# Order of shift sums, squares and rescaled chunks around three unscaled products in a two-block float32 transformer

### What does this kernel compute?

```python
def rms_norm(x, gain):
    return x * lax.rsqrt(jnp.mean(x * x, axis=-1, keepdims=True) + EPS) * gain

def swiglu(h, w_in, w_out):
    a, b = jnp.split(h @ w_in, 2, axis=-1)
    return (jax.nn.silu(a) * b) @ w_out

def sandwich(x, mod, g_pre, g_post, fn):
    shift, scale, gate = mod
    h = rms_norm(x, g_pre) * (1.0 + scale[:, None]) + shift[:, None]
    return x + gate[:, None] * rms_norm(fn(h), g_post)

def first_block(x, c, ...):          # D = 1024, 512 tokens, all float32
    for layer in range(2):           # mixer: pool and HGRN2, then dilated attention
        x = sandwich(x, modulation(c, ada_w[layer, 0], ...), ..., mixer)
        x = sandwich(x, modulation(c, ada_w[layer, 1], ...), ..., ffn)
    return x                         # a second block of two layers follows, not touched
```

### What does the change do?

- In front of the first product TensorE now makes the shift columns as well and waits until ScalarE has copied them (`wb_ok`). The three filler matmuls become one ahead of the columns and two behind them. ScalarE does both copies (`shift_out(0)`) before its first chunk.
- The squares of x go through the two buffers of `sq` in place of the eight of `squared`. From the third on, ScalarE waits for a sum of TensorE before it writes one. TensorE takes the sums two at a time, at c = 2, 3, 5 and 6, in place of three and five at c = 3 and 5.
- `part(1, 5)` moves from behind `shift_rows(1)` to a place ahead of `root_rows`.
- The small Silu activation that follows the root on ScalarE in the feed-forward sublayers is gone.
- ScalarE copies the second shift rows after the first rescaled chunk, directly ahead of the shift columns, and several splits and chunks change places.
- VectorE makes the low part of a chunk directly behind its scaled chunk, where it had made the low part of chunk c - 1 behind scaled chunk c. The products and tile rescalings change places with them.

```diff
--- before.py
+++ after.py
@@ -247,7 +247,6 @@
         minus_spl = small[:, 16:20]
         spare = small[:, 60:61]
         moved_by = small[:, 48:52]
-        squared = sb("squared", [P, DC, T], F32, sc0 - 16384)
         mmax = small[:, 20:24]
         rinv8 = small[:, 40:48]
         top8 = small[:, 32:40]
@@ -895,11 +894,6 @@
                                        start=True, stop=True)
                     mm.then_inc(s.wb_mm, 1)
 
-                def square_sums(first, last):
-                    for k in range(first, last):
-                        pe.wait_ge(s.sq_ok, n.up(s.sq_ok))
-                        chunk_sums(B4, squared[:, k, :], k == 0, k == DC - 1).then_inc(s.ss_mm, 1)
-
                 def part(which, c):
                     for t in range(2):
                         at, slot = c * 256 + t * P, slots[which]
@@ -913,25 +907,23 @@
                 pe.wait_ge(s.sh_ok, n.up(s.sh_ok))
                 pe.wait_ge(s.wlo_ok, n.up(s.wlo_ok))
                 shift_rows(0)
-                keep_busy(3, banks[3])
+                keep_busy(1, banks[3])
+                shift_columns(0)
+                keep_busy(2, banks[3])
+                pe.wait_ge(s.wb_ok, cols0 + 1)
                 for c in range(DC):
-                    if c == 3:
-                        pe.wait_ge(s.wb_ok, cols0 + 1)
-                        square_sums(0, 3)
+                    for k in {2: (0, 1), 3: (2, 3), 5: (4, 5), 6: (6, 7)}.get(c, ()):
+                        feature_sum(k)
                     if c == DC - 1:
+                        part(1, 5)
                         root_rows()
                     pe.wait_ge(s.h_ok, h0 + c + 1)
                     part(0, c)
-                    if c == 0:
-                        shift_columns(0)
                     if c == 1:
                         pe.wait_ge(s.wlo_ok, n.up(s.wlo_ok))
-                    if c == 5:
-                        square_sums(3, DC)
                     if 1 <= c <= 5:
                         part(1, c - 1)
                 shift_rows(1)
-                part(1, 5)
                 part(1, 6)
                 shift_columns(1)
                 part(1, 7)
@@ -1706,36 +1698,33 @@
             def load_root():
                 act.activation(spare, eps_rms, ACT.Sqrt)
 
-            def shift_rows_out(which):
+            def shift_out(which):
 
                 act.wait_ge(s.ws_mm, n.up(s.ws_mm))
                 act.activation(tmp[0:2, which, 0:256], B4[0:2, 0:256], ACT.Copy).then_inc(s.ws_cp, 1)
-
-            def shift_out(which):
-
                 act.wait_ge(s.wb_mm, n.up(s.wb_mm))
                 act.activation(moved_by[:, 2 * which:2 * which + 2], B4[:, 256:258], ACT.Copy).then_inc(s.wb_ok, 1)
 
-            def unscaled(ls, banks, then=None):
-
+            def unscaled(ls, banks):
+
+                def square(c):
+                    if c >= 2:
+                        act.wait_ge(s.ss_mm, n.up(s.ss_mm))
+                    act.activation(sq[:, c % 2, :], x[:, c, :], ACT.Square).then_inc(s.sq_ok, 1)
+
+                shift_out(0)
                 for c in range(DC):
                     act.wait_ge(s.x_ok, n.up(s.x_ok))
+                    if c == DC - 1:
+                        square(c)
                     scale = mods[:, ls, 8 + c:9 + c]
                     if c < 2:
                         act.activation(banks[c][:, :], x[:, c, :], ACT.Identity, scale=scale)
+                    act.activation(hhi[:, c, :], x[:, c, :], ACT.Identity, scale=scale).then_inc(s.hi_ok, 1)
                     if c < DC - 1:
-                        act.activation(hhi[:, c, :], x[:, c, :], ACT.Identity, scale=scale).then_inc(s.hi_ok, 1)
-                    act.activation(squared[:, c, :], x[:, c, :], ACT.Square).then_inc(s.sq_ok, 1)
-                    if c == DC - 1:
-                        act.activation(hhi[:, c, :], x[:, c, :], ACT.Identity, scale=scale).then_inc(s.hi_ok, 1)
-                    if c == 0:
-                        shift_rows_out(0)
-                    if c == 2:
-                        shift_out(0)
-                act.wait_ge(s.ss_mm, n.up(s.ss_mm, DC))
+                        square(c)
+                act.wait_ge(s.ss_mm, n.up(s.ss_mm, 2))
                 root(1.0 / D, eps_rms)
-                if then is not None:
-                    act.activation(spare, eps_rms, then)
                 act.wait_ge(s.rr_mm, 2 * ls + 1)
                 act.activation(rstd[:, :], B7[:, :], ACT.Copy).then_inc(s.r2_ok, 1)
 
@@ -1913,19 +1902,19 @@
                     .then_inc(s.sa_ok, 1)
 
             def ffn(ls):
-                unscaled(ls, [LB[(tile[0] + t) % 4] for t in (1, 2)], ACT.Silu)
+                unscaled(ls, [LB[(tile[0] + t) % 4] for t in (1, 2)])
                 read_ = 7 * (ls - 1)
                 act.wait_ge(s.mm, n.up(s.mm, 2))
                 split_next()
                 silu_unscaled(tile[0], 0, ls)
-                shift_rows_out(1)
                 rescaled(ls, (0,), read_)
                 shift_out(1)
-                rescaled(ls, (1, 2), read_)
+                rescaled(ls, (1,), read_)
                 act.wait_ge(s.mm, n.up(s.mm, 2))
+                silu_unscaled(tile[0], 1, ls)
+                rescaled(ls, (2, 3), read_)
                 split_next()
-                silu_unscaled(tile[0], 1, ls)
-                rescaled(ls, (3, 4, 5, 6, 7), read_)
+                rescaled(ls, (4, 5, 6, 7), read_)
                 tile[0] += 4
                 swiglu_in(FF_PARTS[0] - 2)
                 read(8, 1, ACT.Copy, lambda k: m[:, k, :])
@@ -2057,14 +2046,12 @@
                 act.wait_ge(s.tile_mm, 2)
                 split_next()
                 tile_out(0)
-                shift_rows_out(1)
                 rescaled(2, (0,), 7)
+                shift_out(1)
                 tile_out(1)
-                shift_out(1)
-                rescaled(2, (1, 2), 7)
+                rescaled(2, (1, 2, 3), 7)
                 act.wait_ge(s.tile_mm, 4)
                 split_next()
-                rescaled(2, (3,), 7)
                 tile_out(2)
                 rescaled(2, (4, 5), 7)
                 tile_out(3)
@@ -2692,21 +2679,17 @@
                 rescaled(1)
                 scaled_chunk(ls, 0)
                 product(0)
+                low(0)
                 scaled_chunk(ls, 1)
-                low(0)
-                scaled_chunk(ls, 2)
-                low(1)
                 rescaled(2)
                 rescaled(3)
-                scaled_chunk(ls, 3)
+                low(1)
+                scaled_chunk(ls, 2)
+                product(1)
                 low(2)
-                scaled_chunk(ls, 4)
-                low(3)
-                product(1)
-                for c in range(5, DC):
+                for c in range(3, DC):
                     scaled_chunk(ls, c)
-                    low(c - 1)
-                low(DC - 1)
+                    low(c)
                 v.wait_ge(s.ev_d, n.at(s.ev_d) + 4)
                 for j in range(2):
                     split_chunk(sq[:, j, :], hidden(j), s.y_ok)
@@ -2801,15 +2784,11 @@
                     rescale(LB[t][:, :])
 
                 rescaled(0)
-                rescaled(1)
                 for c in range(DC):
                     scaled_chunk(ls, c)
-                    if c:
-                        low_part(c - 1, (B5, B6), mods[:, ls, c - 1:c])
-                    if c == 2:
-                        rescaled(2)
-                        rescaled(3)
-                low_part(DC - 1, (B5, B6), mods[:, ls, DC - 1:DC])
+                    if c in (0, 2, 3):
+                        rescaled({0: 1, 2: 2, 3: 3}[c])
+                    low_part(c, (B5, B6), mods[:, ls, c:c + 1])
                 v.wait_ge(s.h_ok, n.at(s.h_ok))
                 chain(v.memset(dvt[:, :, 64:P], 1.0))
                 chain(v.memset(mrn[:, :].bitcast(F32), 0.0))
```

### Where does the old version spend its time?

The page is one execution under the profiler, slowest core; times in us unless marked ns, Lnnn a source line. Parts: engine busy times, 40 slices in busy tenths (PEclk is TensorE's granted clock), DMA queues, the critical chain, the costliest instruction groups (busy, mean ns, idle before and its releaser), DMA issues.

```text
span 2814.1 us, 35829 instructions
## 1 busy us (share of the span) xinstructions
PE 2723.7 (97%) x14090; PEld 2230.1 (79%) x14090; DVE 1186.9 (42%) x1915; ACT 936.8 (33%) x1305; POOL 921.2 (33%) x221
## 2 busy tenths in 40 slices
PE   8998999999999999999999999999998999999997
PEld 7887788888788877888877778888876777888886
DVE  6556444253522225101259733614433563361542
ACT  3353422222533334222244524212234543421222
POOL 2220244443332223344432123444432112344441
PEclk9999999999999999999999999999999999999999
DMA  7520334443222212233221012222221111222221
GB/s 302 187 113 37 127 134 164 180 164 120 86 68 70 80 46 75 93 101 103 76 89 69 31 53 102 93 97 97 93 80 49 42 46 54 103 90 100 94 96 54
DMA packets 44173, 271.43 MB, mean 96 GB/s; under 512 B 5087, under 2 KB 8695, under 8 KB 15896
## 3 DMA queue, kind: packets, MB, share of 16 engines
q1 hardware_dynamic: 40032, 266.23, 26.9%
q10 hardware_dynamic: 4024, 3.54, 0.6%
HBM read 267.62 MB, written 2.13 MB: 96 GB/s over the span
## 4 chain that ended last, share of the span: by engine, by line
PE 68%; issue 23%; POOL 4%; DVE 3%; ACT 1%; POOLq 0%; DVEq 0%; ACTq 0%
PE lin L709 19%; PE lin L710 19%; PE lin L711 19%; POOL wlo L674 4%; PE bank L1216 2%; PE lin L1196 2%; PE bank L843 1%; PE bank L1208 1%; PE bank L868 1%; PE bank L1495 0%; PE bank L1372 0%; PE lin L851 0%; DVE tmp L2900 0%; PE bank L1352 0%; PE bank L1183 0%
## 5 line engine op out<-in xcount | busy, mean ns | idle before, releaser
L674 POOL TENSOR_TENSOR wlo<-raw,whi 128x2048 fp32r<-128x2048 f32 (+3 forms) x213 | 920.8, 4323 | 1854.2 <-ACT whi L1667 1854.2
L709 PE MATMUL lin<-hhi,whi 128*128 128x512 f32 x1976 | 782.6, 396 | 11.5 <-DVE hlo L2416 2.6
L711 PE MATMUL lin<-hhi,wlo 128*128 128x512 f32 x1976 | 770.5, 390 | 0.0
L710 PE MATMUL lin<-hlo,whi 128*128 128x512 f32 x1976 | 770.2, 390 | 0.0
L1667 ACT ACTIVATE whi<-raw 128x2048 fp32r<-128x2048 f32 (+3 forms) x213 | 384.2, 1804 | 963.9 <-PE lin L711 900.8
L709 PEld LDWEIGHTS lin<-hhi,whi 128*128 128x128 f32 x1976 | 371.5, 188 | 101.2 <-issue 10.2
L709 PE MATMUL lin<-ghi,whi 128*128 128x512 f32 x1120 | 441.1, 394 | 3.0 <-DVE sq L2856 1.2
L710 PE MATMUL lin<-glo,whi 128*128 128x512 f32 x1120 | 437.0, 390 | 0.0
L711 PE MATMUL lin<-ghi,wlo 128*128 128x512 f32 x1120 | 436.6, 390 | 0.0
L711 PEld LDWEIGHTS lin<-hhi,wlo 128*128 128x128 f32 x1976 | 371.3, 188 | 78.8
L710 PEld LDWEIGHTS lin<-hlo,whi 128*128 128x128 f32 x1976 | 371.7, 188 | 74.8 <-issue 1.2
(11 more groups left out here) (450 smaller groups left out, 2843.6 us busy)
## 6 DMA issues: line engine op xcount, KB each, us to landing
raw<-in_w SPq DMA_DIRECT2D x171, 1024.0 KB, 4.9
adw_a<-in_ada SPq DMA_DIRECT2D x30, 1024.0 KB, 4.9
adw_b<-in_ada SPq DMA_DIRECT2D x18, 1024.0 KB, 6.4
raw<-in_w SPq DMA_DIRECT2D x20, 768.0 KB, 4.4
raw<-in_w SPq DMA_DIRECT2D x16, 640.0 KB, 3.9
raw<-in_w SPq DMA_DIRECT2D x6, 512.0 KB, 3.5
x<-in_x SPq DMA_DIRECT2D x1, 2048.0 KB, 17.0
out<-x SPq DMA_DIRECT2D x8, 256.0 KB, 2.0
```

The lines of the kernel that those rows point to most:

```text
L674: nc.gpsimd.tensor_tensor(wlo[:, slot, 0:size], raw[:, slot, 0:size], whi[:, slot, 0:size].bitcast(F32), ALU.subtract).then_inc(s.wlo_ok, 1)
L709: pe.matmul(dst, lh, rh, start=first, stop=False)
L710: pe.matmul(dst, lh, rl, start=False, stop=False)
L711: return pe.matmul(dst, ll, rh, start=False, stop=last)
```

### How fast was the old version?

| | |
|---|---|
| median of 3 runs | 2814.31 us (2813.9 to 2816.14) |
| the profiled execution's own time | 2816.14 us |
| its span in the trace | 2814.1 us |
| TensorE matmul busy | 2723.7 us, 97% |
| TensorE weight load busy | 2230.1 us, 79% |
| VectorE busy | 1186.9 us, 42% |
| ScalarE busy | 936.8 us, 33% |
| GpSimd busy | 921.2 us, 33% |
| mean granted TensorE clock | 0.991 |

### Faster or slower?

The kernel now needs 0.88% more time.

| | before | after |
|---|---|---|
| median | 2814.16 us | 2839.36 us |
| lowest to highest | 2813.9 to 2816.14 | 2836.29 to 2841.64 |
| ratio, 95% interval | | 1.0088 (1.0069 to 1.0105) |
| span of the profiled execution | 2814.1 us | 2838.9 us |
| TensorE matmul busy | 2723.7 us | 2731.3 us |

The changed kernel is 25.2 us slower, 1.4 us above the top of the range. VectorE (1188.8 us), ScalarE (937.9) and GpSimd (921.2) were busy about as long as before, so the time is TensorE's: new idle time, and matmuls that took longer.

What follows compares the result with a forecast made beforehand. TensorE was taken to bound the kernel, so its new idle time counts: 7.5 (head) + 4.5 (tail) + 5 (chunks) = 17 us, less a little for overlap, gave 2829.5 us, between 2820 and 2838.

Steps and rivals of the forecast that it cites:

- the chunks behind the pair: Behind the pair, unoverlapped steps take some 2.1 us a chunk against TensorE's 1.4: 5 us over two feed-forward places.
- the square buffers: Sums of squares through two buffers: should cost little, as TensorE sums them just in time; no size given.
- Head: Before the first product: copies, shift columns and first chunk in a row make it 2.5 us late, 7.5 us in three places.
- Tail: Around the second shift columns: exposed table load and late rows copy, about 1.5 us in each of three places, 4.5 in all.
- The other side: Fillers and moved product cover the head, the tail keeps its slack: time stays at 2814 us; chance of the same 0.05.

### Why was the prediction right in direction and too low in size?

The prediction was 2829.5 us, with 2820 to 2838 as its range; 2839.36 us was measured, against 2814.16 before, 25.2 us slower where 15 were forecast. Its reasoning was that TensorE bounds the kernel and hardly waits before, so that new waits in the three sublayers with an unscaled pair (two feed-forward, one attention) would set the cost. That held. A place below is the stretch of such a sublayer from its shift rows to the products behind its rescaled chunks, and half clock is a stretch of 3.4 us in which TensorE was granted 1.2 in place of 2.4 GHz.

**The main cause.** The sum fell short in two of its terms: the chunks behind the pair, and what it put at little or left out (the square buffers and ScalarE's moved splits). TensorE's idle time in the three places grew from 3.0 to 20.3 us, and the largest part is VectorE's new chunk order, in which the low part of a chunk directly follows its scaled chunk. With the old order alone put back into the changed kernel, idle time fell by 9.6 us to 10.7, and the kernel was 16.2 us above the one before in place of 25.2. Added alone to the kernel before, the new order brought 10.0 us of idle time and made the kernel 17.1 us slower. What was moved to the head of the pair, in front of the first product, and the order at its tail, around the second shift columns, account for 3.6 us of idle time each.

**Head: forecast 7.5 us, the lateness right, the price a little high.** The prediction put rows copy, columns, columns copy and the first chunk in a row behind the shift rows, and the first product 2.5 us late. In the trace of the changed kernel it starts at 329.45, and this place began 0.73 us later than before (323.07 against 322.34), so it is 2.4 us later than 326.34:

```profile
326.13 0.37 ACT L1704 ACTIVATE tmp<-bank 2x256 f32<-2x256 f32 x1 [3.14 <-PE bank L886]
327.19 0.17 ACT L1706 ACTIVATE small<-bank 128x2 f32<-128x2 f32 x1 [0.69 <-PE bank L893]
...
327.88 0.71 ACT L1723 ACTIVATE hhi<-x,mods 128x512 fp32r<-128x512 f32 x1
```

```profile
329.45 0.47 PE L708 MATMUL lin<-hhi,whi 128*128 128x512 f32 x1 [1.24 <-DVE hlo L2390]
```

But the shift columns, 0.5 us of TensorE, now stand ahead of this product and no longer behind it, which the prediction did not take off: the second chunk's products start 2.1 us later into the place than before (8.28 against 6.17). With the columns and both copies put back behind the first product the places were 3.2, 2.0 and 3.0 us shorter. The first and the last of these hold a half clock that went; in the attention, where it stayed, the gain was 2.0. In the time of the whole kernel only 1.2 us showed, within the noise.

**Tail: forecast 4.5 us; 6.2 measured, half clock included.** The prediction put the table load and the late rows copy in front of the second shift columns, in all three places. In the feed-forward places both show in ScalarE's timeline, where split, load, Silu and chunk stand ahead of the copy that TensorE waits for:

```profile
353.65 1.92 ACT L1659 ACTIVATE whi<-raw 128x2048 fp32r<-128x2048 f32 x1 [0.80 <-PE lin L710]
355.59 1.28 ACT L1901 ACT_TABLE_LOAD   x1
356.88 0.69 ACT L1901 ACTIVATE tmp<-lin,small 128x512 f32<-128x512 f32 x1
357.47 0.68 ACT L1746 ACTIVATE hhi<-bank,mods 128x512 fp32r<-128x512 f32 x1
358.04 0.36 ACT L1704 ACTIVATE tmp<-bank 2x256 f32<-2x256 f32 x1
```

The attention has no such load: there the wait grew from 0.8 to 2.7 us by the order alone. With the early Silu, the early rows copy and the moved product put back the places were 2.6, 1.0 and 2.7 us shorter, and again the half clock went in the first and the last. The Trainium skill (ScalarE: Activation LUTs, What ACT_TABLE_LOAD costs) gives 1283 ns for a load, and the trace agrees with 1.28 us. The page adds some 1.38 us of drain to each switch. Here the Silu starts 0.01 us behind the load, and the measurement decides: the load cost 1.3 us.

**Chunks behind the pair: forecast 5 us, the step that failed.** The prediction took 2.1 us a chunk on VectorE and ScalarE against 1.4 on TensorE, and 2.5 to 3 us of waiting in each of the two feed-forward sublayers; it left the attention out. The waits there came as forecast, 2.7 and 2.8 us. But the pace was 2.36 us a chunk, as the three instructions follow each other with some time at each handover between the engines:

```profile
369.52 0.75 DVE L2403 SCALAR_TENSOR_TENSOR hlo<-bank,mods,hhi 128x512 fp32r<-128x512 f32 x1 [0.84 <-ACT hhi L1746]
371.16 0.69 ACT L1746 ACTIVATE hhi<-bank,mods 128x512 fp32r<-128x512 f32 x1 [1.67 <-DVE bank L2373]
371.88 0.75 DVE L2403 SCALAR_TENSOR_TENSOR hlo<-bank,mods,hhi 128x512 fp32r<-128x512 f32 x1 [0.82 <-ACT hhi L1746]
```

Before, VectorE had the next scaled chunk to do while ScalarE made the high part, and low parts could follow 1.45 us apart:

```profile
360.46 0.75 DVE L2416 SCALAR_TENSOR_TENSOR hlo<-bank,mods,hhi 128x512 fp32r<-128x512 f32 x1
361.91 0.74 DVE L2416 SCALAR_TENSOR_TENSOR hlo<-bank,mods,hhi 128x512 fp32r<-128x512 f32 x1
```

TensorE pays the whole difference between 2.36 and 1.4, 1.0 us a chunk, of which its waits show 0.7; the rest counts as busy. With the new order alone on the kernel before, each feed-forward place took 4.3 us more, at full clock. In the attention TensorE takes a chunk in six matmuls, 1.4 us, as in the others, so it waits there too: 3.2 us in the changed kernel. There ScalarE, in order, did a weight split and two tile copies between two chunks, so that one low part came 3.5 us behind the one before it:

```profile
767.01 1.90 ACT L1659 ACTIVATE whi<-raw 128x2048 fp32r<-128x2048 f32 x1
768.81 0.68 ACT L1999 ACTIVATE dqr<-lin,small 128x512 fp32r<-128x512 f32 x1
769.38 0.69 ACT L2000 ACTIVATE dqk<-lin,small 128x512 f32<-128x512 f32 x1
769.95 0.69 ACT L1746 ACTIVATE hhi<-bank,mods 128x512 fp32r<-128x512 f32 x1
```

```profile
771.48 0.50 PE L708 MATMUL lin<-hhi,whi 128*128 128x512 f32 x1 [1.89 <-DVE hlo L2403]
```

The attention alone became 3.6 us shorter when the order was put back. Over the three places the term measured 8.9 us in the changed kernel, although the half clock grew there, and 16.2 us when it was added alone; 1.5 of the 16.2 are a half clock that began ahead of the attention's place.

**Squares in two buffers: forecast "little"; ScalarE's moved splits: not in the sum. 7.5 us left, which failed as well.** With the order at the head and the tail of the pair and VectorE's chunk order all put back, the kernel was still 6.9 us above the one before, and its three places 7.5 us longer. TensorE waits for no square, as the prediction said. But it changes four times between products and sums where it had changed twice. From product to product a group of two sums cost 0.77 us beyond the products' own pace, groups of three and five 0.99 and 1.43: four times 0.77 against 2.42 is 0.7 us more in each place. The whole stretch from the second products to the spread root took 18.5 us in place of 17.6 in a feed-forward place, and 1.0 more in the attention too. The attention took 4.5 us more in all: beside this 1.0, 1.8 came with a wait of 1.4 us for a low part behind ScalarE's moved weight split, and 1.5 was a half clock that began ahead of the place. Neither the buffers nor the splits were put back by themselves, so this division is read from one trace.

**The clock: not in the sum.** In each of the three places of the changed kernel TensorE ran 3.4 us at the half level, and in none of the kernel before. By the pace of the matmuls that is some 5 us in all. With head or tail put back two of the three stretches were gone. With more filler matmuls ahead of the first product and ahead of the second shift columns both feed-forward places stayed at the full level, but were only 1.0 and 0.7 us shorter. With the chunk order put back more of it came. So it goes with the idle time there, but which wait brings it was not settled. About as much was given back elsewhere: the same instructions behind the third place took 945.2 us where they had taken 949.5.

**The other side.** That all delays would be absorbed, at 2814 us, did not happen: every part that was put back shortened the places.

### What carries over to other kernels?

When TensorE has no idle time, look for chains that cross engines and come back (VectorE to ScalarE to VectorE for each chunk) and compare their pace with what TensorE needs for one chunk: here 2.4 against 1.4 us. One chunk of other work between the two halves on VectorE hides the way over ScalarE, and without it every chunk pays. Count the matmuls of each consumer for each place separately, read the in-order engine for long instructions between two chunks, and allow something for half clock among clustered waits. Take off what a moved piece of work no longer costs where it stood.

### What was not expected of the hardware?

The half clock of 3.4 us came behind a wait of 1.6 us in the feed-forward places and of 1.9 us in the attention, in places where TensorE was busy for 90% of the time (53.0 of 58.8 us). It is not tied to one wait: in three of the kernels it also came at the start of the attention's place, behind two waits of 1.1 and 0.8 us that the kernel before has too, at full clock (granted 1.00 from 711 to 715 us). Over later, unchanged instructions the two kernels differed by 4.3 us, so a part of a few us can't be read from the whole time of one kernel; stretches between the same instructions, cut from the traces, agreed within 0.3 us between the two feed-forward places of every kernel.
